# Stick-breaking tail sums as two rounded matmuls each, and the first norm's root placed directly behind its square

**Profiler page.** The page is one execution under the profiler, slowest core; times in us unless marked ns, Lnnn a source line. Parts: engine busy times, 40 slices in busy tenths (PEclk is TensorE's granted clock), DMA queues, the critical chain, the costliest instruction groups (busy, mean ns, idle before and its releaser), DMA issues.

```text
span 519.1 us, 6913 instructions
## 1 busy us (share of the span) xinstructions
PE 447.4 (86%) x2150; PEld 334.9 (65%) x2150; DVE 336.7 (65%) x707; ACT 274.0 (53%) x534; POOL 104.0 (20%) x154
## 2 busy tenths in 40 slices
PE   0699999999999999999999933999999999999200
PEld 0476676776767667867778832777777777777100
DVE  2947484757575744627524775695985995997186
ACT  4624544545454565734411452675875875976142
POOL 3010000000000000001000005034564663673311
PEclk9999999999999999999999965899999999999755
DMA  7139221212121210000003494999999899810263
GB/s 283 34 131 359 82 85 45 81 40 81 40 81 40 81 42 23 19 0 2 0 2 128 169 375 129 394 414 417 375 411 369 345 395 372 326 61 20 102 258 162
DMA packets 17618, 87.90 MB, mean 169 GB/s; under 512 B 5696, under 2 KB 5824, under 8 KB 12864
## 3 DMA queue, kind: packets, MB, share of 16 engines
q1 hardware_dynamic: 12416, 79.27, 39.7%
q0 software_dynamic: 5184, 8.40, 4.5%
HBM read 85.56 MB, written 12.58 MB: 189 GB/s over the span
## 4 chain that ended last, share of the span: by engine, by line
PE 77%; DVE 10%; DMA 4%; issue 4%; ACT 3%; SPq 0%; DVEq 0%; ACTq 0%; POOL 0%; POOLq 0%
PE bank L511 24%; PE bank L760 5%; PE bank L765 4%; PE bank L767 4%; PE bank L766 4%; PE bank L602 3%; PE bank L536 3%; PE bank L633 3%; PE bank L745 3%; PE bank L634 3%; PE bank L635 3%; PE bank L547 3%; PE bank L787 3%; PE bank L557 3%; PE bank L791 3%
## 5 line engine op out<-in xcount | busy, mean ns | idle before, releaser
L511 PE MATMUL bank<-hT_high,w_qv_high 128*128 128x512 f32 x128 | 53.7, 419 | 1.7 <-DVE hT_low L1140 1.6
L880 ACT ACTIVATE attn<-attn,neg_max 128x128 f32<-128x128 f32 (+3 forms) x48 | 26.7, 557 | 52.8 <-DVE neg_max L1171 52.8
L511 PE MATMUL bank<-hT_low,w_qv_high 128*128 128x512 f32 x128 | 51.0, 398 | 0.0
L511 PE MATMUL bank<-hT_high,w_qv_low 128*128 128x512 f32 x128 | 50.9, 398 | 0.0
L1431 DVE TENSOR_TENSOR set_low<-set,gu_high 128x1024 fp32r<-128x1024 f32 x36 | 42.9, 1218 | 3.1 <-issue 1.4
L442 POOL TENSOR_SCALAR_AFFINE_SELECT wide<-wide 128x128 f32<-128x128 f32 x8 | 3.3, 411 | 190.5 <-ACT wide L940 190.5
L1013 ACT ACTIVATE gu_high<-set 128x1024 fp32r<-128x1024 f32 x36 | 37.1, 1063 | 4.0 <-PE bank L767 2.2
L765 PE MATMUL bank<-gu_high,xT_high 128*128 128x512 f32 x96 | 39.1, 407 | 0.0
L766 PE MATMUL bank<-gu_high,xT_low 128*128 128x512 f32 x96 | 37.6, 392 | 0.0
L467 POOL COPY scatter_at<-slot_to 128x1 int32 x16 | 19.9, 1242 | 75.5 <-DVE wide L1455 75.5
L1240 DVE SCALAR_TENSOR_TENSOR x_rows<-bank,mix_root,x_rows 128x512 f32<-128x512 f32 x24 | 17.9, 750 | 22.9 <-PE bank L635 22.6
(11 more groups left out here) (235 smaller groups left out, 1132.4 us busy)
## 6 DMA issues: line engine op xcount, KB each, us to landing
set<-w_expert SPq DMA_DIRECT2D x12, 2048.0 KB, 12.5
w_raw<-w_qkv SPq DMA_DIRECT2D x24, 512.0 KB, 3.5
set<-w_expert SPq DMA_DIRECT2D x12, 1024.0 KB, 14.0
attn<-w_expert SPq DMA_DIRECT2D x4, 2048.0 KB, 13.8
mixer_w<-w_out SPq DMA_DIRECT2D x1, 4096.0 KB, 14.2
attn<-w_expert SPq DMA_DIRECT2D x4, 1024.0 KB, 7.5
set<-y_dram SPq DMA_DIRECT2D x4, 1024.0 KB, 7.9
x_rows<-x SPq DMA_DIRECT2D x4, 512.0 KB, 6.6
```

The source lines that it names most:

```text
L511: mm = pe.matmul(dst[:, :], w_split[w][of_w][:, c, :], hT[of_h][:, c, :], start=(c + k == 0), stop=(c == KC - 1 and k == 2))
L880: act.activation(prob[:, u % 4, 0:w], prob[:, u % 4, 0:w], ACT.Exp, bias=neg_max[:, u:u + 1], scale=-1.0, accum_out=den[:, u:u + 1]).then_ ...
```

**Old kernel.**

| | before |
|---|---|
| median of 3 runs | 522.87 us (522.48 to 522.9) |
| profiled execution, own time | 520.85 us |
| its span | 519.1 us |
| PE busy | 447.4 us, 86% |
| DVE busy | 336.7 us, 65% |
| ACT busy | 274.0 us, 53% |
| PE's share of the chain that ended last | 77% |
| L602 (`stick_tail`) in that chain | 3% |

**Reference program.**

```python
def rms_norm(x, g):
    y = x * lax.rsqrt(jnp.mean(x * x, axis=-1, keepdims=True) + NORM_EPS)
    return y * g

def stick_breaking_attention(q, k, v):          # per head, query t, key s
    z = einsum(q, k) * scale
    past = k_pos < t
    log_not = where(past, log_sigmoid(-z), 0.0)
    tail = lax.cumsum(log_not, axis=3, reverse=True) - log_not
    a = where(past, exp(log_sigmoid(z) + tail), 0.0)
    return einsum(a, v)

x = x + concat(RMSNorm(o_moba), RMSNorm(o_stick), RMSNorm(o_dilated)) @ w_out
x = x + HierMoE(RMSNorm(x))                     # 16 experts, 2 for each token
return rms_norm(x, final_norm_g)
```

**Change tried.** Part one: softplus is split into a high part, rounded to fp32r by ScalarE, and a low part, the rest, by VectorE. Each suffix-sum matmul becomes two, one with each part, with fp32r copies of the constant weights. The high part has one buffer for all groups, where `log_count` and `neg_dist` lay. Group 1 thus waits for `sq_summed`, as the squares use that place. The orders of VectorE's steps around it change. Part two: in the first norm a tile's root comes directly behind its square, every later step moves up by one turn, the gain is loaded after the second tile of x, and VectorE waits for it only before its first use.

```diff
+            wide_low = rounded.enter_context(nc.sbuf_tensor("wide_low", [P, 2 * TILES * SEQ], mybir.dt.float32r))
+        soft_low = [wide_low[:, a * sb_n:(a + 1) * sb_n] for a in range(2)]
+        soft_high = attn_low[:, soft_at:soft_at + sb_n]
+            tri_r, ones_r = (projecting.enter_context(nc.sbuf_tensor(n, [P, P], mybir.dt.float32r)) for n in ("tri_r", "ones_r"))
...
-                if t == 0:
+                if t == 1:
                     sp.dma_start(gain_row[:, :], gain1.partition_broadcast(P)).then_inc(gain_in, 16)
...
                     for jj in reversed(range(j, TILES)):
-                        mm = pe.matmul(Z[j][:, (jj - j) * P:SB_W[j]], (neg_tri if jj == j else neg_ones)[:, :],
-                                       soft[a][:, SB_AT[jj]:SB_AT[jj] + SB_W[jj]], start=False, stop=(jj == j),
-                                       skip_group_check=True)
+                        for of in (soft_high, soft_low[a]):
+                            mm = pe.matmul(Z[j][:, (jj - j) * P:SB_W[j]], (tri_r if jj == j else ones_r)[:, :],
+                                           of[:, SB_AT[jj]:SB_AT[jj] + SB_W[jj]], start=False,
+                                           stop=(jj == j and of is not soft_high), skip_group_check=True)
...
+            pe.wait_ge(signs_ready, 1)
...
-            for t in range(TILES + 3):
+            for t in range(TILES + 2):
                 if t < TILES:
                     act.wait_ge(x_in[t], 16)
                     act.activation(h_rows[:, t, :], x_rows[:, t, :], ACT.Square, accum_out=ss[:, t:t + 1]).then_inc(squares_done, 1)
-                if 1 <= t <= TILES:
-                    root(var[:, t - 1:t], rs[:, t - 1:t], lambda: act.wait_ge(root_in, t), root_ready)
-                if 2 <= t < TILES + 2:
+                    root(var[:, t:t + 1], rs[:, t:t + 1], lambda: act.wait_ge(root_in, t + 1), root_ready)
+                if 1 <= t < TILES + 1:
...
+            def round_soft(n, a, j):
+                g = 2 * (n - SOFT_PAIRS) + a
+                cols = slice(SB_AT[j], SB_AT[j] + SB_W[j])
+                if g == 1:
+                    act.wait_ge(sq_summed, 2)
+                act.wait_ge(soft_made, g * TILES + TILES - j)
+                act.activation(soft_high[:, cols], soft[a][:, cols], ACT.Copy).then_inc(soft_rounded, 1)
...
                     act.activation(cols, cols, ACT.Ln, bias=1.0).then_inc(ln_done, 1)
+                    if j + 1 < TILES:
+                        round_soft(n, a, j + 1)
+                round_soft(n, a, 0)
...
-            dve.wait_ge(gain_in, 16)
-            for t in range(TILES + 3):
+            for t in range(TILES + 2):
...
             dve.wait_ge(iota_ready, 5 + len(SLOPES))
+            dve.tensor_copy(tri_r[:, :], neg_tri[:, :])
+            dve.tensor_copy(ones_r[:, :], neg_ones[:, :]).then_inc(signs_ready, 1)
...
+            def soft_rest(n, a, j):
+                g = 2 * (n - SOFT_PAIRS) + a
+                cols = slice(SB_AT[j], SB_AT[j] + SB_W[j])
+                dve.wait_ge(soft_rounded, g * TILES + TILES - j)
+                dve.tensor_tensor(soft_low[a][:, cols], soft[a][:, cols], soft_high[:, cols].bitcast(F32),
+                                  ALU.subtract).then_inc(soft_ready, 1)
...
-            for j in reversed(range(TILES)):
-                soften(n, 1, j)
+            soften(n, 1, 3)
+            soften(n, 1, 2)
             wo_rest(SOFT_PAIRS)
+            dve.wait_ge(sq_summed, 2)
+            soft_rest(n, 1, 3)
+            soften(n, 1, 1)
+            soft_rest(n, 1, 2)
+            soften(n, 1, 0)
+            soft_rest(n, 1, 1)
+            soft_rest(n, 1, 0)
             split_low(n + 1, 2)
-            dve.wait_ge(sq_summed, 2)
```

More of the change, by code:

```diff
@@ L107, in decoder_layer @@
         o_all = sb("o_all", [P, PAIRS, SEQ])
+        with ExitStack() as rounded:
+            wide_low = rounded.enter_context(nc.sbuf_tensor("wide_low", [P, 2 * TILES * SEQ], mybir.dt.float32r))
         wide = sb("wide", [P, 2 * TILES * SEQ])
@@ L119, in decoder_layer @@
         bias = part(attn, 2 * SEQ).rearrange("p (a n) -> p a n", a=2)
+        soft_at = at[0]
         log_count = part(attn, 2 * SEQ).rearrange("p (a n) -> p a n", a=2)
@@ L249, in decoder_layer @@
         z_done, ln_done, soft_ready = sem("z_done"), sem("ln_done"), sem("soft_ready")
+        soft_made, soft_rounded, signs_ready = sem("soft_made"), sem("soft_rounded"), sem("signs_ready")
         stick_sum, stick_exp, stick_ready = sem("stick_sum"), sem("stick_exp"), sem("stick_ready")
@@ L845, in _ @@
                     act.activation(h_rows[:, t, :], x_rows[:, t, :], ACT.Square, accum_out=ss[:, t:t + 1]).then_inc(squares_done, 1)
-                if 1 <= t <= TILES:
-                    root(var[:, t - 1:t], rs[:, t - 1:t], lambda: act.wait_ge(root_in, t), root_ready)
-                if 2 <= t < TILES + 2:
+                    root(var[:, t:t + 1], rs[:, t:t + 1], lambda: act.wait_ge(root_in, t + 1), root_ready)
+                if 1 <= t < TILES + 1:
                     for half in range(2):
-                        act.wait_ge(turned, 2 * (t - 2) + half + 1)
-                        high, turned_rows = hT_part(0, t - 2, half)
+                        act.wait_ge(turned, 2 * (t - 1) + half + 1)
+                        high, turned_rows = hT_part(0, t - 1, half)
                         act.activation(high, turned_rows, ACT.Copy).then_inc(hT_high, 1)
-                if t in (TILES, TILES + 2):
-                    split_high(0, (t - TILES) // 2)
+                if t in (TILES - 1, TILES + 1):
+                    split_high(0, (t + 1 - TILES) // 2)
             act.wait_ge(count_ready, 1)
@@ L1130, in _ @@
                     variance(var[:, t:t + 1], ss[:, t:t + 1], D)
[L1131 to L1134, removed]
+                    dve.wait_ge(root_in, t + 1)
+                    refine(var[:, t:t + 1], rs[:, t:t + 1], nt[:, t:t + 1])
+                    if t == 0:
+                        dve.wait_ge(gain_in, 16)
+                    dve.scalar_tensor_tensor(out=h_rows[:, t, :], in0=x_rows[:, t, :], scalar=rs[:, t:t + 1], in1=gain_row[:, :],
                                              op0=ALU.mult, op1=ALU.mult).then_inc(rows_ready, 1)
-                if 2 <= t < TILES + 2:
+                if 1 <= t < TILES + 1:
                     for half in range(2):
-                        dve.wait_ge(hT_high, 2 * (t - 2) + half + 1)
-                        (high, turned_rows), (low, _) = hT_part(0, t - 2, half), hT_part(1, t - 2, half)
+                        dve.wait_ge(hT_high, 2 * (t - 1) + half + 1)
+                        (high, turned_rows), (low, _) = hT_part(0, t - 1, half), hT_part(1, t - 1, half)
                         dve.tensor_tensor(low, turned_rows, high.bitcast(F32), ALU.subtract).then_inc(hT_ready, 1)
-                if t in (TILES, TILES + 2):
-                    split_low(0, (t - TILES) // 2)
+                if t in (TILES - 1, TILES + 1):
+                    split_low(0, (t + 1 - TILES) // 2)
             dve.wait_ge(iota_ready, 5 + len(SLOPES))
+            dve.tensor_copy(tri_r[:, :], neg_tri[:, :])
+            dve.tensor_copy(ones_r[:, :], neg_ones[:, :]).then_inc(signs_ready, 1)
             own.step(dve.tensor_scalar(count, neg_dist, float(-P), None, ALU.is_ge))
@@ L1250, in soften @@
                 diag = soft[a][:, SB_AT[j]:SB_AT[j] + P]
-                dve.tensor_tensor(diag, diag, before[:, :], ALU.mult).then_inc(soft_ready, 1)
+                dve.tensor_tensor(diag, diag, before[:, :], ALU.mult).then_inc(soft_made, 1)
+            def soft_rest(n, a, j):
[4 more added lines that the diff above has]
+                                  ALU.subtract).then_inc(soft_ready, 1)
             def o_rest(n):
@@ L1262, in _ @@
                 soften(n, 0, j)
+                if j + 1 < TILES:
+                    soft_rest(n, 0, j + 1)
+            soft_rest(n, 0, 0)
             evac_vT(n)
@@ L1294, in _ @@
             soften(n, 0, 2)
+            soft_rest(n, 0, 3)
             add_mixed(2, 3)
             soften(n, 0, 1)
+            soft_rest(n, 0, 2)
             add_mixed(3, 4)
             soften(n, 0, 0)
-            add_mixed(4, FILLS[1])
+            soft_rest(n, 0, 1)
+            add_mixed(4, 5)
+            soft_rest(n, 0, 0)
+            add_mixed(5, FILLS[1])
             for k in range(2, SOFT_PAIRS):
@@ L1302, in _ @@
             add_mixed(FILLS[1], FILLS[2])
-            for j in reversed(range(1, TILES)):
-                soften(n, 1, j)
+            soften(n, 1, 3)
+            soften(n, 1, 2)
+            soft_rest(n, 1, 3)
             add_mixed(FILLS[2], FILLS[2] + 1)
+            soften(n, 1, 1)
+            soft_rest(n, 1, 2)
             soften(n, 1, 0)
+            soft_rest(n, 1, 1)
+            soft_rest(n, 1, 0)
             o_rest(SOFT_PAIRS)
```

**Effect.** The kernel now needs 1.3% less time.

The changed kernel took 516.26 us (median of 4 runs, 513.67 to 519.02) against 522.88 us for the kernel before (522.48 to 523.21, 4 runs): a ratio of 0.9874, 95% interval 0.9837 to 0.9911, so 6.6 us less. The profiled execution took 516.72 us with a span of 515.0 us; before it was 520.85 and 519.1 us. That is only 4.1 us less, and the traces must account for the difference.

What follows compares the result with a forecast made beforehand. The prediction took TensorE, running without a gap around the four tails, as the bound. Time before 522.9, less 6.6 for tails, plus 1.3 for new waits, less 0.6 for the first norm: 517.0 us, range 514.8 to 520.6.

Steps and rivals of the forecast that it cites:

- The main cause: Around the four tails: TensorE runs without a gap, so shorter tails end the kernel sooner unless a new wait appears.
- The tails' size: The four tails: 20 fp32r products each, about 2.7 us instead of 4.34 us, saving 6.6 us in all.
- The estimate of 0.11 us for a narrow product: Each tail's fourteen products of 256 or 128 columns: half today's mean tail instruction, 1.5 us together.
- The new waits: Around the tails: new waits take 1.3 us in all; projection behind the second starts only 0.6 to 0.8 us earlier.
- The tight place: Second group: rounding waits for the squares' sums; weight split and variances, needed by the projection at 222.10, queue behind it.
- The first norm: First tile: gain's landing and the root behind the second square delay it; 0.6 us saved at the projection's start.
- The other side: Four tails: 128-column products at float32's rate, save 3.3 us; stalls 4 us or more: about 523.5 us; slower 0.03.

**Why the prediction was right, and which of its terms were not.**

**The main cause.** The prediction said that TensorE runs without a gap around the four tails, so that shorter tails end the kernel sooner. The runs bear this out. In the stretch that holds the tails, from the last softmax pair to the end of the output projection, TensorE was busy for 107.65 of 107.75 us in the kernel before. The tails' change alone took 516.57 us against 522.57 us before (ratio 0.9889, 0.9845 to 0.9934), and this stretch fell from 107.75 to 101.99 us, as in the whole change; the granted clock in it was 1.00 in both. With all the added rounding work but float32 products again, the stretch was 107.69 us and the time 521.96 us (ratio 0.9982, 0.9959 to 1.0005). So the main cause is the shorter time of TensorE's products: a tail is 2.75 to 2.85 us instead of 4.34 us, although it has twice as many products. A float32 product went at about 1.7 ns a column, and two fp32r products over the same columns cost 1.1 ns together. One place isn't TensorE's alone: behind the first tail the chain of waits goes through an exponent, the rounding of weights and their rest (202.36 to 205.24 us before), while TensorE does other work. These steps too start when the tail ends, and the place took 2.88 us before and after, so it passed the saving on.

**The tails' size.** Forecast were 2.7 us a tail and 6.6 us in all; measured were 2.75 to 2.85 us a tail, and the four together save 17.37 - 11.16 = 6.2 us. The estimate of 0.11 us for a narrow product of the first tail was close: those of 256 columns take 0.14 us on average, those of 128 about 0.09 us.

**The new waits.** This is the step that was mis-sized. The prediction gave back 1.3 us to new waits and expected the projection behind the second tail to start only 0.6 to 0.8 us earlier. It started 3.5 us earlier (222.10 and 218.58 us), 1.2 us of which came from before the tails, and it waited 0.26 us. The four tails save 6.2 us and the stretch around them lost 107.75 - 101.99 = 5.76 us, so all that was given back is 0.45 us. The variances do come later than before (218.30 against 217.66 us), but the work ahead had moved up by 2.8 us (1.2 us from the first norm, 1.6 us from the first tail), and the queue that makes them moved with it: I had held them against the old schedule. The tight place itself was named rightly. In the changed kernel the chain of waits goes around the second tail, through those steps of ScalarE and VectorE. With TensorE's low products left out, the second tail ended sooner and the projection waited 1.20 us for the variances, so that nothing of what this tail saved arrived; of the 5.6 us that half the products save in all four, 2.94 us did.

**The first norm.** The prediction left 0.6 us; the first projection started 1.46 us earlier in the trace, and 1.2 us were left where the stick-breaking heads begin. That second number is from one pair of traces: the stretch between the two points holds the same products and took 161.9 to 164.0 us over eight traces. Alone the part took 521.18 us against 522.57 (ratio 0.9969, 0.9944 to 0.9995). Its reason was half right. The gain's landing was what held the first norm, and moving the load and its wait alone took 521.28 us (ratio 0.9952, 0.992 to 0.9985). The root's new place adds nothing: with equal first multiplications at 7.76 us, the first projection started at 23.09 us with it and at 22.56 us without it, since its later multiplications come at 10.45, 14.34 and 18.22 us, 3.9 us apart after the first, and without it at 11.32, 14.54 and 17.70 us, 3.2 to 3.6 us apart. The two kernels without the tails' change agree: from the first multiplication to the projection are 15.34 us with the root moved and 14.92 us without. Whether that half microsecond reaches the end could not be told from the times.

**The other side.** The prediction's way to no gain had two halves: fp32r products of 128 columns at float32's rate, 0.21 us each, and 4 us or more of stalls in the four groups, together near 523.5 us (523.0 us with stalls of 4 us and its own term for the norm). The trace shows 0.05 to 0.12 us a product and 0.45 us given back, so neither half came. The Trainium skill, "TensorE: Matmul & The Clock Gate", section "Wait — 56ns, not 53.3ns?", gives 55 to 56 ns from start to start for a product of 128 columns at the full clock. The shortest spacings here (197.36 to 197.42 us) agree; five of the eight products of 128 columns in the first tail took 0.11 to 0.12 us, and what holds those was not tried.

**The sum.** Forecast 522.9 - 6.6 + 1.3 - 0.6 = 517.0 us; by the traces 522.9 - 6.2 + 0.45 - 1.2 = 515.95 us; measured 516.26 us. Two errors of the same sign, in the waits and in the norm, were partly covered by a tail saving that was set too high. That the sums come within 1 us of the measured median is partly luck: the four runs of the changed kernel lie 5.4 us apart.

**Why the two profiled spans differ by 4.1 us only.** Up to the end of the output projection the changed kernel is 6.9 us ahead. Then 2.9 us are lost in a part that the change doesn't touch. That part took 194.3 to 199.6 us over eight traces, whichever kernel it was, and the trace before had the shortest. One place of it can be read directly. The last down projection of the kernel before, in its timeline:

```profile
481.58 0.49 PE L787 MATMUL bank<-gu_high,actT_high 128*128 128x512 f32 x1 [2.00 <-DVE actT_low L1442]
481.92 0.40 PE L789 MATMUL bank<-gu_high,actT_low 128*128 128x512 f32 x1
482.15 0.39 PE L791 MATMUL bank<-attn_low,actT_high 128*128 128x512 f32 x1
```

and of the kernel after:

```profile
475.99 0.79 PE L796 MATMUL bank<-gu_high,actT_high 128*128 128x512 f32 x1 [2.00 <-DVE actT_low L1489]
476.57 0.63 PE L798 MATMUL bank<-gu_high,actT_low 128*128 128x512 f32 x1
477.00 0.63 PE L800 MATMUL bank<-attn_low,actT_high 128*128 128x512 f32 x1
```

The idle time before is 2.00 us in both, yet the products start 0.23 us apart before and 0.43 us apart after: 2.4 GHz in one, 1.2 GHz in the other. In the seven us around them the granted clock is 1.00 before and 0.76 after, and from the last weights' issue to the load of the results are 39.21 and 40.73 us, which is 1.5 us of the 2.9. Of the eight traces five had the slow form, among them kernels with and without the change: 40.7 to 40.9 us from that issue to that load, against 39.2 to 39.5 us in the other three. Another 0.8 us lies before the first gather, which began 19.53 us behind the output projection before and 20.33 us after; there the chain of the kernel after waited for the store of the normed rows, which took 9.44 us. What made up the last 0.5 us was not followed.

**What to carry to other kernels.**

Where TensorE has no gap, a plain float32 product is worth splitting even when its other operand is exact, because two fp32r products cost two thirds of it; the rounding and the subtraction are free only while they fit behind products that TensorE has anyway, so look for the queue behind them and hold it against the schedule after the change, not the one before. When two profiled spans disagree with the medians, cut both traces at common points and compare stretch by stretch: the stretches that the change doesn't touch say how much of the difference is chance. An input that is needed late should be loaded and waited for late; one wait at the top of a queue cost more here than the order that looked wrong.

**What the runs showed of the hardware.**

- The same 24 products of the first projection took 7.11 to 8.45 us in eight traces, because the first 6 to 13 of them start 0.43 us apart, the spacing of 512 columns at 1.2 GHz, and the others 0.23 us apart, that of 2.4 GHz. The profile's clock row doesn't always show it: from 24 to 28 us it reads 0.50 with the tails' change alone, but 1.00 in the kernels before and after, with the same 0.43 us. The Trainium skill, "TensorE: Matmul & The Clock Gate", section "What's actually happening", says that the same kernel can measure 6, 11 or 14 slow products; the traces agree that it varies, here from 6 to 13.
- An equal idle time of 2.00 us before the last down projection left the clock at 2.4 GHz in three traces; in five the products went at the spacing of 1.2 GHz at once or a few products later, which cost 1.5 us.
- The time of the kernel before itself ran from 520.76 to 525.75 us over 25 runs, while the first four had lain within 0.8 us. A range taken from three or four runs says little of the spread.
- A gain row that was loaded as the third transfer instead of the second held the first multiplication until 7.8 to 8.4 us where it was the last to arrive, against a landing at about 6.5 us, and the second tile of x was squared at 5.4 to 6.1 us instead of 7.8 to 7.9 us.
